# A transformer layer on eight cores: waits on single buffers in place of four fences, another order in the preparation of the attention, weighted keys on GpSimd

## What was changed

1. **Fences.** Those behind both input projections, behind S's MLP and behind P's MLP are gone; those before and after the mLSTM stay (`fence(q, 2 * ji + 1)`, `fence(q, 2 * ji + 2)`). The rings are handed on from stage to stage. In their place stand waits on single events: ACT waits for the written-out rows of S before P's `qT` and `v1`, and for `ckvf`, `kr` and P's outputs of them before `QT`; the attention waits for `qlnT` and `ckvT` tile by tile; GpSimd waits for S's last product before it loads `wkv` over `ub`. In S `V` moves behind `QT` in SBUF, in P `QT` moves last.
2. **The last latents** (transposes of tile 15, or of tile 7 in P, and of the context) move into prep, behind `kv` 0 and `kv` 1.
3. **Order of prep.** `qT` i stands in step 2i + 3 (it was 2i + 1), on TensorE and ACT. Of `rows` TensorE's part stands two steps behind the others'. `trs` has one buffer in prep, as before.
4. **Weighted keys.** `kw` moves from DVE to GpSimd, one unit ahead of the state it is needed for; TensorE waits for GpSimd in place of DVE.

```
 def prep_order(J):
-        for n in range(max(n_steps, 16)):
+        for n in range(max(n_steps, 18)):
             if n < J.NK:
                 yield "kv", n
+            if n == 0:
+                yield "latent", J.NT - 1
+            if n == 1:
+                for ti in range(J.NT, J.NK):
+                    yield "latent", ti
...
-            if n % 2 == 1 and n // 2 < 8:
-                yield "qT", n // 2
+            if n % 2 == 1 and 0 <= (n - 3) // 2 < 8:
+                yield "qT", (n - 3) // 2
             if n in (2, 5, 8, 11, 14):
                 yield "rows", (n - 2) // 3
+            if n in (4, 7, 10, 13, 16):
+                yield "rows on TensorE", (n - 4) // 3
...
 def tensor_program(q):
...
-            tensor_in(q, J, *(rings if ji == 0 else (Ring(t, where) for t in ps_p)))
-            fence(q, 4 * ji + 1)
-            tensor_attend(q, J)
-            fence(q, 4 * ji + 2)
+            tensor_in(q, J, *rings)
+            tensor_attend(q, J, *rings)
+            fence(q, 2 * ji + 1)
             tensor_mlstm(q, J)
-            fence(q, 4 * ji + 3)
-            tensor_out(q, J)
-            fence(q, 4 * ji + 4)
+            fence(q, 2 * ji + 2)
+            rings = [Ring(t, where) for t in ps_p]
+            tensor_out(q, J, *rings)
...
 def tensor_attend (kv, kf, q):
+                q.wait_ge(*in_act.of(j, "ckvT", i))
+                q.wait_ge(*in_act.of(j, "ckvT", k1 // 128 - 1))
+                q.wait_ge(*in_act.of(j, "qlnT", i))
...
 def scalar_in (query, keys_values):
+            if not J.isS:
+                q.wait_ge(*o_y[0].of("S", 3))
+            if not J.isS:
+                q.wait_ge(*o_y[1].of("S", 7))
...
 def scalar_attend (qT):
                 q.wait_ge(*at_pe.of(j, "qT", i))
+                q.wait_ge(*in_dve.of(j, "ckvf", J.NT - 1))
+                q.wait_ge(*in_pool.of(j, "kr", J.NT - 1))
+                if not J.isS:
+                    for k in range(2):
+                        q.wait_ge(*o_lat[k].of(j, "kr", 6 + k))
...
 def gpsimd_mlstm(q, J):
+        def weighted(x):
+            q.wait_ge(*ml_pe.of(j, "U", x.u - 2))
+            pool.tensor_tensor(out=J.kw[x.u % 2][:].rearrange("p (h c) -> p h c", h=4), in0=J.ktok[:, x.tile, :].rearrange("p (h c) -> p h c", h=4), in1=J.TS[:, 1, x.row:x.row + 4].unsqueeze(2).to_broadcast([128, 4, 128]), op=ALU.mult).then_inc(*ml_pool(j, "kw", x.u))
+
         behind = {x.prev: x for x in J.units if x.prev >= 0}
+        weighted(J.units[0])
...
         for x in J.units:
+            if x.u + 1 < len(J.units):
+                weighted(J.units[x.u + 1])
             if x.next is not None:
                 q.wait_ge(*ml_dve.of(j, "C", x.u))
                 decayed(x.ci, x.next, behind[x.u].u)
```

More of the change, by code:

```diff
@@ L59, in take, with left, one @@
         return self.tiles[i], (before[0].of(*before[1]) if before else (None, 0))
+    def left(self, i):
+        return self.freed[i][0].of(*self.freed[i][1])
+    def one(self, i):
+        ring = Ring(self.tiles[i:i + 1], self.where)
+        ring.freed = self.freed[i:i + 1]
+        return ring
 class Arena:
@@ L153, in emit @@
     l_wd = [signal("l_wd%d" % i, 16) for i in range(2)]
-    o_y = signal("o_y", 16)
+    o_y = [signal("o_y%d" % i, 16) for i in range(2)]
     s_fence = nc.alloc_semaphore("s_fence")
@@ L452, in in_order @@
                     yield "turn", g + 1
-        for ti in range(J.NT - 1, J.NK):
-            yield "latent", ti
     def key_blocks(J):
@@ L508, in tensor_program @@
     def tensor_program(q):
-        rings = big, trs, sml = [Ring(t, where) for t in ps_p]
+        rings = [Ring(t, where) for t in ps_p]
         q.wait_ge(*ada_dve.of("scT", 1))
         for b in range(4):
-            ps, freed = sml.take(("ada", b), ada_dve, "ada", b)
+            ps, freed = rings[2].take(("ada", b), ada_dve, "ada", b)
             q.wait_ge(*freed)
@@ L619, in tensor_in, with tensor_latent, tensor_attend @@
                 lowrank(i)
-            elif what == "latent" and i < J.NT:
-                latent(i)
             elif what == "latent":
-                context(i - J.NT)
-    def tensor_attend(q, J):
+                tensor_latent(q, J, trs, i)
+    def tensor_latent(q, J, trs, ti):
         pe, j = nc.tensor, J.s
-        big, trs, sml = Ring(ps_p[0], where), Ring(ps_p[1][0:1], where), Ring(ps_p[2], where)
+        if is_own(ti):
+            pt, freed = trs.take((j, "qln", ti), in_act, j, "qlnT", ti)
+            q.wait_ge(*freed)
+            q.wait_ge(*in_dve.of(j, "qln", ti))
+            for c in range(3):
+                mm = pe.transpose(pt[:, c * 128:(c + 1) * 128], J.qlnb[ti % 2][:, c * 128:(c + 1) * 128], identb[:])
+            mm.then_inc(*in_pe(j, "qln", ti))
+        pt, freed = trs.take((j, "ckv", ti), in_act, j, "ckvT", ti)
+        q.wait_ge(*freed)
+        if ti < J.NT:
+            q.wait_ge(*in_pool.of(j, "ckvb", ti))
+            src = J.ckvb[ti % 2][:]
+        else:
+            q.wait_ge(*l_ctx.of(j))
+            src = J.ctxb[:, ti - J.NT, :]
+        for c in range(2):
+            mm = pe.transpose(pt[:, c * 128:(c + 1) * 128], src[:, c * 128:(c + 1) * 128], identb[:])
+        mm.then_inc(*in_pe(j, "ckv", ti))
+    def tensor_attend(q, J, big, trs, sml):
+        pe, j = nc.tensor, J.s
+        rows_free = trs.left(1)
+        trs = trs.one(0)
         q.wait_ge(*l_wkv.of(j))
@@ L660, in tensor_attend @@
                 mm.then_inc(*at_pe(j, "krT", i))
-            elif what == "rows":
+            elif what == "rows on TensorE":
+                if i == 0:
+                    q.wait_ge(*rows_free)
                 tensor_rows(q, J, i)
-            else:
+            elif what == "qT":
                 pt, freed = trs.take((j, "qT", i), at_act, j, "qT", i)
@@ L994, in scalar_in, with scalar_latent @@
             elif what == "latent":
-                latent(i)
+                scalar_latent(q, J, i)
+    def scalar_latent(q, J, ti):
+        act, j = nc.scalar, J.s
+        if is_own(ti):
+            q.wait_ge(*in_pe.of(j, "qln", ti))
+            act.copy(out=J.qlnT[:, :, ti * 128:(ti + 1) * 128], in_=where[(j, "qln", ti)][:, 0:384].rearrange("p (c t) -> p c t", c=3)).then_inc(*in_act(j, "qlnT", ti))
+        q.wait_ge(*in_pe.of(j, "ckv", ti))
+        act.copy(out=J.ckvT[:, :, ti * 128:(ti + 1) * 128], in_=where[(j, "ckv", ti)][:, 0:256].rearrange("p (c t) -> p c t", c=2)).then_inc(*in_act(j, "ckvT", ti))
     def scalar_attend(q, J):
         act, j = nc.scalar, J.s
+        q.wait_ge(*ada_dve.of("ghn"))
         for what, i in prep_order(J):
-            if what == "kv":
+            if what == "latent":
+                scalar_latent(q, J, i)
+            elif what == "kv":
                 pb = where[(j, "akv", i)]
```

86 lines of the change are left out of this document (33 added, 53 removed).

## What the kernel has to compute

```
h = RMSNorm(x) * (1 + scale1) + shift1
q, k, v, og, gates, q_lat, kv_lat, k_rope = split(h @ w_in)
hm = mLSTM both directions(q, k, v, gates), normed per head, times sigmoid(og)
ckv = RMSNorm(kv_lat)
Q = head norm(RMSNorm(q_lat) @ w_q_up), rotary      # 8 heads of 64 + 32
K, V = ckv @ w_kv_up; K = head norm([K, k_rope]), rotary
ha = softmax(Q K^T / sqrt(96)) V                    # S: 2048 own and 256 context keys
x += gate1 * ([hm, ha] @ w_out)
x += gate2 * (relu(h2 @ w_mlp_up)^2 @ w_mlp_down)   # h2: RMSNorm(x), modulated
```

## The kernel as it stood

| | |
|---|---|
| median of the runs | 1485.55 us (1482.5, 1485.55 and 1600.99) |
| the profiled execution, whole | 1484.05 us |
| its span on the slowest core (core 3) | 1482.1 us |
| spans of all cores | 1472.0 to 1482.1 us |
| granted TensorE clock, mean | 0.886 to 0.891 |
| busy: PE, DVE, ACT, POOL | 77%, 41%, 40%, 26% |

### Profiler output for the unedited kernel

One profiled execution on the slowest core, in us unless ns is written; L12 is line 12 of the kernel. 1 busy time (PEld: TensorE's weight loads), 2 busy tenths in 40 slices (PEclk: granted clock), 3 DMA queues, 4 the chain that ended last, 5 costly groups with the idle time before them and its releaser, 6 DMA issues.

```text
span 1482.1 us, 18591 instructions; the slowest of 8 cores (1472.0 to 1482.1 us)
## 1 busy us (share of the span) xinstructions
PE 1142.8 (77%) x6232; PEld 571.1 (39%) x6232; DVE 613.3 (41%) x994; ACT 589.9 (40%) x1106; POOL 386.2 (26%) x315
## 2 busy tenths in 40 slices
...
GB/s 163 165 138 29 29 30 71 0 43 57 61 75 37 57 1 1 101 187 54 100 33 125 94 200 92 13 17 1 13 0 58 36 99 192 73 75 40 114 15 99
DMA packets 67567, 103.28 MB, mean 70 GB/s; under 512 B 12116, under 2 KB 38228, under 8 KB 67476
## 3 DMA queue, kind: packets, MB, share of 16 engines
...
...
## 4 chain that ended last, share of the span: by engine, by line
PE 59%; DVE 12%; ACT 11%; issue 9%; DMA 5%; POOL 2%; another core or an unknown queue 1%; DVEq 0%; POOLq 0%; ACTq 0%; SPq 0%
PE pbig_p L888 15%; PE psm_p L876 14%; PE pbig_p L563 5%; PE pbig_p L855 4%; PE pbig_h L708 4%; PE pbig_h L734 3%; DMA wi_S<-w_in 3%; PE pbig_p L582 3%; ACT Eb_S L1057 2%; PE psm_p L549 2%; PE pbig_p L636 1%; PE pbig_p L572 1%; DVE Cst_S L1461 1%; ACT junk L926 1%; DVE rcpb_P L1322 1%
## 5 line engine op out<-in xcount | busy, mean ns | idle before, releaser
L1057 ACT ACTIVATE Eb_S<-pbig_h,ssk_S 128x1024 bf16<-128x1024 f32 x144 | 150.5, 1130 | 9.0 <-PE pbig_h L708 8.7
L888 PE MATMUL pbig_p<-wd_S,ub_S 128*128 128x512 bf16 x512 | 114.2, 383 | 3.3 <-DVE ub_S L1510 3.3
L876 PE MATMUL psm_p<-h2T_S,wu_S 128*128 128x512 bf16 x512 | 113.5, 383 | 3.0 <-ACT rl_S L1152 3.0
L876 PE MATMUL psm_p<-h2T_P,wu_P 128*128 128x512 bf16 x512 | 113.4, 382 | 3.0 <-ACT rl_P L1152 3.0
L1711 POOL TENSOR_TENSOR xmid_S<-xmid_S,tmpy_S 128x1024 f32<-128x1024 f32 x32 | 75.1, 2347 | 153.2 <-DVE tmpy_S L1519 153.2
L1711 POOL TENSOR_TENSOR xmid_P<-xmid_P,tmpy_P 128x1024 f32<-128x1024 f32 x32 | 75.0, 2345 | 151.4 <-DVE tmpy_P L1519 151.4
L888 PE MATMUL pbig_p<-wd_P,ub_P 128*128 128x512 bf16 x512 | 112.3, 379 | 0.0
L1152 ACT ACTIVATE rl_P<-psm_p 128x512 bf16<-128x512 f32 x64 | 38.1, 597 | 173.0 <-PE psm_p L876 158.0
L1152 ACT ACTIVATE rl_S<-psm_p 128x512 bf16<-128x512 f32 x64 | 38.0, 597 | 167.7 <-PE psm_p L876 167.0
L734 PE MATMUL pbig_h<-Eb_S,V_S 128*128 128x512 bf16 x288 | 88.3, 383 | 4.6 <-DVE ocp_S L1319 4.3
L708 PE MATMUL pbig_h<-QT_S,KT_S 96*128 96x512 bf16 x288 | 87.8, 387 | 3.2 <-ACT ssk_S L1035 2.5
...
## 6 DMA issues: line engine op xcount, KB each, us to landing
...
wu_S<-w_up POOLq DMA_DIRECT2D x4, 2048.0 KB, 24.2
wd_S<-w_dn POOLq DMA_DIRECT2D x4, 2048.0 KB, 34.6
...
xmid_S<-xs SPq DMA_DIRECT2D x8, 512.0 KB, 13.4
```

The source lines that it names most:

```text
L876: mm = pe.matmul(ps[:, :], lhsT=J.wu[qq % 2][:, c, fb * 128:(fb + 1) * 128], rhs=J.h2T[:, c, g * 512:(g + 1) * 512], start=c == 0, stop=c ...
L888: mm = pe.matmul(pb[:, nb * 512:(nb + 1) * 512], lhsT=J.ub[g][:, fb, tt * 128:(tt + 1) * 128], rhs=J.wd[qq % 2][:, fb, nb * 512:(nb + 1) * ...
L1057: act.activation(out=J.Eb[n % 3][:], in_=where[(j, "st", n)][:, :], func=AF.Exp, scale=J.ssk[:, i, h:h + 1]).then_inc(*at_act(j, "E", n))
```

## Forecast, written ahead of the run

Prep was taken as bound by the query tile's chain hopping between engines, the mLSTM by a similar chain through DVE. Gains summed to 59.7 us: 1484.05 - 59.7 = 1424.4, with 1.5 to the median 1426 us; range 1404 to 1450.

## On the chip

Faster: a run takes 3.4% less time than it did.

The changed kernel takes 1434.28 us (median of 4 runs, 1428.45 to 1437.98), the kernel before 1484.88 (median of 4). The ratio is 0.966, 95% interval 0.964 to 0.968: 50.6 us less, where 59 were forecast (1426; range 1404 to 1450). The profiled execution took 1428.45 us with a span of 1427.4; over the eight cores the span is 1416.9 to 1427.4. Some executions, whatever the kernel, ran slower at a lower clock (one of the kernel before took 1600.99 us); the medians here include them, the ratios and their intervals leave them out.

What follows compares the result with a forecast made beforehand.

Steps and rivals of the forecast that it cites:

- The fence from S to P: Border from S's last work to P's first `hTg`: without the fence 7.0 us less, bounds 4 to 7.3.
- The fences behind the projections: Between input projection and prep: `sqq` starts earlier without them, gain 3.2 us in P and 2.6 in S.
- Prep's steps: First to eighth `sqq`: reordering shortens the intervals, gain 18.5 us in S, 8.3 and 9.1 in P.
- S's 7.9 us a tile: S's prep: TensorE's work at 1.2 GHz sets each step at 7.9 us, where it was 11.1 a tile.
- No wait of TensorE for `qn` ahead of `qT`: Sign expected in the profile after, in prep: TensorE no longer waits there; one such wait was 3.68 us before.
- rival 1: Prep: another link replaces `qT`, so intervals keep today's length without rows; 1445 us, chance 0.15.
- The weighted keys: mLSTM's second units: `kw` off DVE shortens the periods, gain 4.0 us in S and 7.0 in P.
- The clock rises in prep: Rival, prep: TensorE's clock rises, then ACT's 7.1 us a step decides; 1417 us, chance 0.12.
- GpSimd and DVE hold each other up: Rival, mLSTM: `hmtok` on DVE meets `kw` on GpSimd, 5 us lost in S; 1431 us, chance 0.06.
- Slower, GpSimd as the bound: Rival, mLSTM: if `kw` takes 5 us on GpSimd, every unit waits, 98 us in all; 1523 us, chance 0.03.
- Only fences and `kw` count: Rival: ordering prep gains nothing as `ssq` and `qn` stay in series; 23.8 us gained, 1462 us, chance 0.06.
- The queues stay in lockstep: Prep: same as rival 1; S's interval stays 9.8 us, gains 9.3 in S, 7 and 0 in P.

## Looking back

### Why the prediction was right, and where a step missed

**The fence from S to P**: 6.9 us gained against 7.0. What was named as late next, the load of P's fifth and sixth row tiles, came as named and took 3.0 us; the prediction said "up to 3" and put 0 into the sum, arguing that the loads are used some 8 us later. That is the step that failed. With the load issued early it gave 2.6 back.

**The fences behind the projections**: 2.9 in P against 3.2, 3.9 in S against 2.6 (a stage that wanders by 3.5 us on its own, so S's term is not confirmed).

**Prep's steps**: 17.2 against 18.5 in S, 17.5 against 17.4 in P (from the first to the fourth `sqq` 8.9 against 8.3, from the fourth to the eighth 8.9 against 9.1). The sizes hold, but the reason for S's 7.9 us a tile does not. I took it from TensorE at 1.2 GHz as the engine that sets the step. TensorE with twice the key blocks has 6.6 us more work in S's seven steps, and they grow by 2.3. The stretch from 257.52 to 263.06 shows one way over ACT, DVE and the two kinds of shared buffer (`pbig`, `ptr`) that makes a step longer than TensorE's work. That such ways set all the steps is argued, not shown, since no run gives ACT or DVE more to do there; ACT, busy 55 of S's 79 us, is the nearest rival.

The agreement in S is in part luck. TensorE was quicker than I had it, with the granted clock at 0.87, and the step was longer than TensorE's work. The sum also mixes two bounds: it adds 4.1 us of ACT's items to a step set by TensorE, though by its own numbers ACT had 0.8 us to spare in each of the seven steps, 5.6 in all. Without them it would have been 55.3 us, where 60.8 came. In P's sum three times 3.4 stands as 10.4; it is 10.2.

**The lag of qT and of the rows**: the prediction gave no split, but called the query tile's chain the bound. That step failed as well: the rows alone turned out to be worth more (10.9 to 3.6 us in S, 8.0 to 5.7 in P), though TensorE had waited longer for `qn` (21.6 us) than for the rows (14.2). "No wait of TensorE for `qn` ahead of `qT`" came true only in part: `qT` still waits, and where the trace was followed, at 263.06, it was for the single `ptr` buffer. The wait for `pbig` is 13.6 us in S (9.9 + 3.7) against 21.6 for `qT` before: it took over part of it, as rival 1 had feared, not all.

**The weighted keys**: 4.9 against 4.0 in S, 6.8 against 7.0 in P, 12.2 against 11.0 when undone. The period in P is 5.22 where 1.2 less than 6.48 was forecast; in S 5.75 was forecast, and only two units have 5.73 and 5.74, the others 5.36 or less. On GpSimd `kw` takes 1.04 us, the lower bound, where I had written 1.3.

**The rivals.** *The clock rises in prep*: it did, from 0.74 and 0.69 to 0.89 and 0.82 with the gaps partly closed. The Trainium skill's rule (TensorE: Matmul & The Clock Gate, "Part 1: The HAM clock gate") that activity lifts the clock goes with the rows. But the rival's price, ACT's 7.1 us a step, did not come: S's mean is 8.7, and no engine is full. *GpSimd and DVE hold each other up*: they did, in the kernel before. There `kw` on DVE took 1.27 us in the second units where half of all `kw` take 0.68, and `Cd` on GpSimd 1.32 where its shortest takes 1.04; with `kw` gone from DVE, `Cd` takes 1.10, and 1.32 again when it is put back. The Trainium skill (SBUF — State Buffer, "Who interferes with whom") says that a DVE instruction with two SBUF inputs and a GpSimd instruction that reads SBUF contend. By that rule the move takes a clash away, where I had used it as a rule against the change. The clash that the rival named did not grow: `hmtok` takes 0.87 us on the mean in S (0.91 before) and 1.25 in P in both kernels. *Slower, GpSimd as the bound*: with `kw` three times, some 3.2 us, the mLSTM loses 32.5 us, where its working gave 25 to 35; at 1.04 it has no hold. *Only fences and `kw` count* falls with the kernels that undo the lags: 18.0 and 25.4 us come back. *The queues stay in lockstep* falls with the interval, 8.7 us a tile on the mean (60.8 over 7) where 9.8 was its figure.

**The rest of the miss.** The last `tmpy_P` of the cores ends 54.5 us earlier (median, 1472.8 to 1418.3), the profiled executions differ by 55.6, the medians of the runs by 50.6. The median is 8.3 us over the forecast. 4.1 of it lie within the profiled execution (59.7 forecast, 55.6 come): the 3.0 of P's projection, 1.3 of S's prep, 0.8 of P's tail, 0.7 behind S's mLSTM and 0.3 behind P's, less what came out better. The other 4.2 are the way from the profiled execution, the quickest of the four runs, to the median: 5.8, where the forecast had 1.5. Their place is not settled. The stage that varies most from kernel to kernel is the one with the state writes, 9.5 to 20.3 us with the closing wait, and within the changed kernel it is 9.4 to 18.0 from core to core.
